# A PEER kernel on one core: every sixth row of the first gather stage multiplied by GpSimd and summed by ScalarE

## The chip, the cores and the metric

The kernel runs on one core of a Trainium2 chip. The metric is the device time of one execution in microseconds (us), lower is better; the number reported is the median of several runs.

## What is computed

Two transformer blocks, one behind the other, on 512 tokens of width 1024. The change lies in the last layer of the second block, a PEER layer: every token picks 16 experts in each of 8 heads, that is 128 rows of a table of 16384 rows. Of `u_tab` each chosen row is multiplied with the token and summed to one number (the first-table stage), which goes through a GELU and a gate; of `v_tab` the rows chosen are added up with these weights (the second-table stage).

```python
def block(xb):
    q = (xb @ w_query).reshape(TOKEN_BLOCK, P_HEADS, 2, P_HALF)
    s = jnp.einsum('thpk,hpnk->thpn', q, sub_keys).astype(jnp.float32)
    sv, si = lax.top_k(s, P_TOPK)
    ...
    fv, fpos = lax.top_k(cand, P_TOPK)
    eidx = jnp.take_along_axis(cidx, fpos, axis=-1)
    g = jax.nn.softmax(fv, axis=-1)
    u = u_tab[eidx]
    act = jax.nn.gelu(jnp.einsum('td,thkd->thk', xb, u).astype(jnp.float32), approximate=False)
    return jnp.einsum('thk,thkd->td', (g * act).astype(xb.dtype), v_tab[eidx])
```

## The kernel before

All five engines have a program of their own, written out in order by hand; semaphores named after steps (`dot`, `dn`, `vm`, ...) join them. The 512 tokens are four blocks `t` of 128, one token per partition. The part that matters runs from about 1063 us to the end, in the order of `STAGES`: U0, V0, U1, V1, V2, V3.

**A U stage** (first table) goes over k = 0 to 127. Row k is a tile of 128x1024 float32 (512 KB), one table row for each token of the block, fetched by an indirect DMA that GpSimd issues (`gather`, L2699). VectorE multiplies it with the tokens `h2[:, t, :]` and sums it in one instruction (`dot`, L2006), which puts one number per token into `act[:, t, k]` and frees the tile. Blocks 2 and 3 have no such stage: TensorE multiplies the whole first table with them (`dense`, L1113). It reads 128 panels of 512 KB (`ucols`), which SyncE loads into three buffers of `raw`; two panels (j even, j odd) fill a bank of PSUM, and ScalarE moves each pair to `Aj` (L2545). There are two such banks, so that pair p+2 waits until pair p is moved. `BESIDE` spreads other work over the k of a stage: in U0 `dense` 0 to 63 over all k, so that pair p is moved by ScalarE at k = 4p+3, and some of the top-16 searches of the other blocks (`topk`, VectorE) at k = 20 to 124.

**A V stage** (second table) gathers 128 rows of `v_tab` in the same way and TensorE multiplies four of them at a time by 32-column windows that hold the weights (L1177). It begins when U0's numbers are whole: ScalarE's GELU (L2600) over `act`, VectorE's product with the gates (L2121), a transpose and a copy (L2123), ScalarE's windows (L2590).

**The tiles** of the gathered rows are a ring that `gs` and `slot_at` fix beforehand. In U0 there are 12 of them from k = 24 on; from then on gather n (counted over all stages) takes the tile of gather n-12, and waits until that one was used (`gather_before`). In the trace the tiles carry the names of the buffers in which they lie: B2b, big, more, hres, raw. At gather 128 two more come.

The wait of an instruction holds up all that is queued behind it on its engine; GpSimd has nothing else to do in U0 than to issue the 128 gathers, then V0's.

Of the kernel before, what the change touches and what calls it, by code (L numbers as in the profile page):

```python
# [11 lines left out]
ALU = mybir.AluOpType  # L12
# [39 lines left out]
NB = 128  # L52
# [15 lines left out]
EARLY_DOTS = {4: (0, 2), 5: (2, 3), 6: (3, 6), 7: (6, 10), 8: (10, 14), 9: (14, 18)}  # L68
EARLY = 18

STAGES = (("U", 0), ("V", 0), ("U", 1), ("V", 1), ("V", 2), ("V", 3))
# [21 lines left out]
class Lane:  # L93
# [35 lines left out]
    "meta_r", "gl_d", "gl_z", "gl_k", "gl_r", "hn_r", "fin_r", "tk_f", "dn", "dv", "ex_b", "ex_a", "ex_i", "ex", "ex_p",  # L129
    "gw_t", "gw_c", "wn",   # L130
)
# [5 lines left out]
    ("sw_maps", ("sw_e", "sw_c", "sw_x")), ("df_maps", ("df_e", "df_c")), ("id_products", ("id_t", "w_t", "gw_t")),  # L137
    ("fin_sums", ("fin_m", "fin_o"))) for n in steps}


def build(nc, packs, rows, brows, x, meta, W, skT, ucols, utab, vtab, out):
    ctx = ExitStack()
    with ctx:
# [255 lines left out]
        at = Marks()  # L399
# [77 lines left out]
        def gather_before(st, t, k):  # L477

            n = follows[STAGES.index((st, t)) * NB + k]
            if n is None:  # L480
                return None
            ps, pt = STAGES[n // NB]
            return ("dot", pt, n % NB) if ps == "U" else ("vm", pt, n % NB // 4 * 4 + 3)

# [698 lines left out]
        def vector_program(e):  # L1183
# [923 lines left out]
            for st, t in STAGES:  # L2107
                if st == "U":
                    for k in range(NB):
                        if t and k == 0:  # L2110
                            finish(0)
                        if t and k == 40:
                            finish_out(0)
                        if t or k >= EARLY:
                            dot(t, k)
# [19 lines left out]
        def scalar_program(e):  # L2135
# [434 lines left out]
            def beside_gathers(st, t, i):  # L2570
                for what, a, z in pace(st, t, i):
                    for n in range(a, z):
# [7 lines left out]
                        else:  # L2580
                            ext(n)

            def windows(t, s):

# [8 lines left out]
            for st, t in STAGES:  # L2593
                if st == "U":
                    for k in range(NB):
                        if (t, k) == (0, 16):
                            weights(0)
                        beside_gathers(st, t, k)
                    A.wait_ge(*at["dot", t, 127])
                    e.activation(w_[:, t, :], act[:, t, :], ACT.Gelu).then_inc(*A.mark("gelu", t))  # L2600
# [9 lines left out]
        def gpsimd_program(e):  # L2610
# [83 lines left out]
            def gather(st, t, k, idx):  # L2694
                i, _ = gathered(st, t, k)
                before = gather_before(st, t, k)
                for m in (fresh[i] if before is None else (at[before],)):
                    G.wait_ge(*m)
                e.indirect_dma_start(gs[i], None, utab if st == "U" else vtab, bass.IndirectOffsetOnAxis(ap=idx, axis=0)  # L2699
                                     ).then_inc(sems[f"l_g{i}"], 16)  # L2700

            def rstd_out(t):
                G.wait_ge(*at["fin_m", t])
                power(sm[:, 8:9], sm[:, 0:1], 128, 1).then_inc(*G.mark("fin_r", t))

            for st, t in STAGES:
                for k in range(NB):
                    if (st, t, k) == ("U", 1, 32) or (t >= 2 and k == 40):
                        rstd_out(t - 1)
                    if st == "U":  # L2710
                        G.wait_ge(*at[decoded(t, k)])
                        if t and k >= BEHIND:
                            for what, a, z in pace("U", t, k - BEHIND):
                                if what == "dense" and z > a:
                                    G.wait_ge(*at["dn", z - 1])
                        gather(st, t, k, eid[:, t, k:k + 1])
                    else:
                        m, j = divmod(k, 4)
                        G.wait_ge(*at["id_c", t])
                        gather(st, t, k, eidT[:, t, 32 * j + m:32 * j + m + 1])  # L2720
# [195 lines left out]
```

## Time and profile before

| | us |
|---|---|
| median of 3 runs | 2274.78 |
| lowest and highest | 2274.34, 2276.41 |
| the profiled execution, its own time | 2275.85 |
| its span in the trace | 2274.1 |
| TensorE busy in the span | 1990.5 (88%) |
| VectorE busy | 1312.9 (58%) |
| GpSimd busy | 895.8 (39%) |
| ScalarE busy | 638.2 (28%) |

The page gives the span in 40 slices of 57 us. Its shares are averages over stages with different limits, so the stage that is changed, from 1063 us to about 1353 us, has to be read by itself, with the windows of that stretch, the order of time on one engine, and the waits. "Issue" ahead of a GpSimd instruction is time in which it waited for nothing that the trace shows.

### The profile page before, as it was taken

The page shows a single profiled execution, that of the slowest core. Times are in us where ns is not written, and L with a number is a line of the kernel's source. Part 1 is how long each engine was busy: PE and PEld are TensorE (multiplying, and loading weights), DVE is VectorE, ACT ScalarE, POOL GpSimd, SP SyncE. Part 2 cuts the span into 40 slices and gives each one's busy share as a digit, 9 for nine tenths or more (in the row PEclk, how much of TensorE's full clock was granted, in tenths as well). Part 3 has the DMA queues.
Part 4 walks back from the last instruction along what each step waited for, and adds up shares of the span by engine and source line. Part 5 has one row for each costly group of instructions (what it writes and reads, how often), then busy time and mean ns, then how long its engine had stood idle before and what let it go on. Part 6 is the DMA issues. An engine that isn't in the chain of part 4 may idle for free.

```text
span 2274.1 us, 31435 instructions
## 1 busy us (share of the span) xinstructions
PE 1990.5 (88%) x12481; PEld 1535.8 (68%) x12481; DVE 1312.9 (58%) x2926; ACT 638.2 (28%) x1077; POOL 895.8 (39%) x821
## 2 busy tenths in 40 slices
PE   9999989999999999889999988899889888755554
PEld 8786879898898787688888865568778555311111
DVE  4875467767446557765979887779866233300000
ACT  4335432322245333432111114441111244300000
POOL 0510000000000000011557657767667777777774
PEclk9999999999999999999999999999999999976777
DMA  5110244444321311024899999989999999999997
GB/s 205 59 38 23 108 159 187 183 185 185 112 93 47 106 62 56 9 85 162 315 348 414 415 415 392 379 339 416 403 409 418 419 418 417 416 416 417 417 416 308
DMA packets 147058, 589.52 MB, mean 259 GB/s; under 512 B 16336, under 2 KB 16464, under 8 KB 134368
## 3 DMA queue, kind: packets, MB, share of 16 engines
q0 software_dynamic: 110592, 402.70, 44.3%
q1 hardware_dynamic: 35136, 178.27, 20.6%
q10 hardware_dynamic: 1184, 6.53, 0.7%
q8 instruction: 100, 1.64, 0.3%
q14 instruction: 46, 0.38, 0.0%
HBM read 583.77 MB, written 3.67 MB: 258 GB/s over the span
## 4 chain that ended last, share of the span: by engine, by line
PE 25%; DVE 15%; POOL 11%; DMA 11%; issue 6%; ACT 1%; DVEq 0%; SPq 0%; POOLq 0%; ACTq 0%
PE ps L1113 6%; DVE cols L2006 5%; POOL big L2699 4%; PE ps L572 4%; DMA big<-vtab,big 4%; PE ps L574 4%; PE ps L573 4%; POOL Aj L2699 3%; PE ps L1177 3%; PE ps L1126 2%; DMA raw<-ucols 2%; DMA Aj<-vtab,big 2%; POOL more L2699 1%; POOL raw L2699 1%; POOL hres L2699 1%
## 5 line engine op out<-in xcount | busy, mean ns | idle before, releaser
L1113 PE MATMUL ps<-rowb,raw 128*128 128x256 f32 x2048 | 460.1, 385 | 19.1 <-DMA raw<-ucols 17.2
L1113 PEld LDWEIGHTS ps<-rowb,raw 128*128 128x128 f32 x2048 | 389.0, 192 | 87.5 <-issue 19.1
L2621 POOL TENSOR_TENSOR small<-small,cols 128x1 f32<-128x1 f32 (+3 forms) x33 | 28.7, 873 | 894.4 <-DVE small L1622 386.7
L1177 PE MATMUL ps<-big,cols 128*32 128x512 f32 x804 | 257.6, 712 | 47.0 <-DMA Aj<-vtab,big 18.2
L1177 PE MATMUL ps<-Aj,cols 128*32 128x512 f32 x484 | 195.6, 789 | 70.9 <-DMA big<-vtab,big 34.0
L2699 POOL DMA_INDIRECT big<-vtab,big x201 | 197.2, 981 | 75.2 <-issue 58.5
L2545 ACT ACTIVATE Aj<-ps 128x512 f32<-128x512 f32 x64 | 68.2, 1068 | 405.0 <-PE ps L1113 405.0
L572 PE MATMUL ps<-xhb,whb 128*128 128x512 f32 (+1 forms) x424 | 165.2, 390 | 8.9 <-issue 5.1
L2699 POOL DMA_INDIRECT big<-utab,cols x112 | 147.3, 1315 | 57.8 <-issue 29.3
L573 PE MATMUL ps<-xhb,wlb 128*128 128x512 f32 (+1 forms) x424 | 162.0, 382 | 0.0
L574 PE MATMUL ps<-xlb,whb 128*128 128x512 f32 (+1 forms) x424 | 161.5, 381 | 0.0
L2006 DVE CUSTOM_DVE_ANT_0 cols<-big 128x1024 bf16<-128x1024 f32 x112 | 135.5, 1226 | 36.8 <-DMA big<-utab,cols 31.6
L2078 DVE TENSOR_TENSOR cols<-ps,g2b 128x512 f32<-128x512 f32 x8 | 5.2, 688 | 254.2 <-PE ps L1177 254.0
L1126 PE MATMUL ps<-Aj,Ir 128*128 128x64 f32 x1024 | 141.1, 283 | 9.8 <-DVE cols L2059 8.0
L572 PE MATMUL ps<-whb,ah 128*128 128x256 f32 x512 | 146.0, 285 | 0.8 <-DVE al L1656 0.8
L573 PE MATMUL ps<-whb,al 128*128 128x256 f32 x512 | 143.9, 281 | 0.0
L574 PE MATMUL ps<-wlb,ah 128*128 128x256 f32 x512 | 143.8, 281 | 0.0
L2153 ACT ACTIVATE whb<-raw 128x2048 fp32r<-128x2048 f32 (+1 forms) x51 | 96.6, 1894 | 166.5 <-DMA raw<-ff 107.7
L2059 DVE TENSOR_TENSOR cols<-cols,ps 128x512 f32<-128x512 f32 x64 | 43.6, 688 | 170.0 <-PE ps L1126 170.0
L1221 DVE TENSOR_TENSOR wlb<-raw,whb 128x2048 fp32r<-128x2048 f32 (+1 forms) x51 | 115.9, 2272 | 40.4 <-ACT whb L2153 37.3
L1126 PEld LDWEIGHTS ps<-Aj,Ir 128*128 128x128 f32 x1024 | 129.8, 199 | 12.6 <-issue 9.4
L2556 ACT ACTIVATE Ir<-ps,cols 128x512 f32<-128x512 f32 x128 | 87.1, 681 | 157.8 <-PE ps L1126 149.5
(398 smaller groups left out, 4834.4 us busy)
## 6 DMA issues: line engine op xcount, KB each, us to landing
raw<-ucols SPq DMA_DIRECT2D x128, 512.0 KB, 6.8
raw<-ff SPq DMA_DIRECT2D x32, 1024.0 KB, 4.9
raw<-ada SPq DMA_DIRECT2D x24, 1024.0 KB, 4.8
raw<-w SPq DMA_DIRECT2D x23, 1024.0 KB, 4.8
raw<-wo SPq DMA_DIRECT2D x8, 1024.0 KB, 4.8
raw<-wq SPq DMA_DIRECT2D x8, 1024.0 KB, 4.9
hres<-x SPq DMA_DIRECT2D x8, 512.0 KB, 5.1
out<-hres SPq DMA_DIRECT2D x7, 512.0 KB, 11.2
```

Of the source, the lines that this page charges most:

```text
L572: e.matmul(o, lhsT=lh, rhs=rh, start=(k == 0), stop=False)
L573: e.matmul(o, lhsT=ll, rhs=rh, start=False, stop=False)
L574: ins = e.matmul(o, lhsT=lh, rhs=rl, start=False, stop=(k == n - 1))
L1113: ins = e.matmul(PS[b][:, c:c + 256], lhsT=un[j % NU][:, k, :], rhs=h2T[k // 4][:, k % 4, :], start=(k == 0), stop=(k == 7))
L1126: ins = e.matmul(PS[b][:, c:c + JC], lhsT=Ir[:, (g % 2) * 512 + q * 128:(g % 2) * 512 + (q + 1) * 128], rhs=Atd[:, 4 * g + q, :], start=Tr ...
L1177: ins = e.matmul(PS[hf][32 * j:32 * j + 32, :], lhsT=win[:, c0:c0 + 32], rhs=gs[i][:, hf * 512:(hf + 1) * 512], start=(m == 0), stop=(m == ...
L1221: e.tensor_tensor(lo, raw_of(n), hi.bitcast(F32), ALU.subtract).then_inc(*V.mark("lo", u))
L2006: e.tensor_tensor_reduce(out=junk[k % 3], in0=gs[i], in1=h2[:, t, :], scale=1.0, scalar=0.0, op0=ALU.mult, op1=ALU.add, accum_out=act[:, t ...
L2153: e.activation(hi, raw_of(n), ACT.Copy).then_inc(*A.mark("hi", u))
L2545: e.activation(Adt[:, jl:jl + 2, :], PS[2 + pair % 2][:, :].rearrange("p (j t) -> p j t", j=2), ACT.Copy).then_inc(*A.mark("dv", pair))
L2556: e.activation(one, PS[KEYS2[g % 2]][:, :], ACT.Abs, bias=pidx).then_inc(*A.mark("ex_a", r, g))
L2699: e.indirect_dma_start(gs[i], None, utab if st == "U" else vtab, bass.IndirectOffsetOnAxis(ap=idx, axis=0)).then_inc(sems[f"l_g{i}"], 16)
```

## The change

Eighteen of U0's rows, k = 23, 29, ..., 125 (`POOLED`), are no longer taken by VectorE's `dot`. GpSimd multiplies such a row with `h2[:, 0, :]` in place (`row_product`, L2718 of the changed kernel), and ScalarE then sums it with a Copy that has an accumulator, in place as well (`row_sum`, L2588). GpSimd's product of row k stands behind the issue of gather k+5 and waits for row k's landing; that of row 125 stands ahead of the issue of V0's gather 2. ScalarE's sum of row k stands at its k+8 and waits for the product. The gather that takes over the tile of such a row waits for ScalarE's sum (`row_s`) where it waited for VectorE's `dot`. ScalarE's sum of row 125 and a wait for it stand ahead of the GELU. The ring of tiles, the gathers and the rest are unchanged.

```diff
--- before.py
+++ after.py
@@ -67,6 +67,7 @@
 
 EARLY_DOTS = {4: (0, 2), 5: (2, 3), 6: (3, 6), 7: (6, 10), 8: (10, 14), 9: (14, 18)}
 EARLY = 18
+POOLED = tuple(range(23, 126, 6))
 
 STAGES = (("U", 0), ("V", 0), ("U", 1), ("V", 1), ("V", 2), ("V", 3))
 
@@ -127,7 +128,7 @@
     "gl_ex", "gl_el", "gl_sq", "gl_mix", "sw_e", "sw_c", "sw_x", "mx_hi", "csil", "ff_r", "ff_hi", "cv_u",
     "cv_s", "mg_a", "ml_b2", "lam_e", "hn_a", "ml_e", "df_e", "df_c", "o_hi", "tk_x", "gelu", "rstd",
     "meta_r", "gl_d", "gl_z", "gl_k", "gl_r", "hn_r", "fin_r", "tk_f", "dn", "dv", "ex_b", "ex_a", "ex_i", "ex", "ex_p",
-    "gw_t", "gw_c", "wn", 
+    "gw_t", "gw_c", "wn", "row_p", "row_s",
 )
 
 SHARED = {n: whole for whole, steps in (
@@ -135,7 +136,7 @@
     ("ml_products", ("ml_c", "ml_m", "ml_k", "ml_o")), ("df_products", ("df_s", "df_t", "df_o")),
     ("sw_sums", ("sw_b", "sw_m", "sw_p")), ("df_sums", ("df_m", "df_p", "df_h")), ("ml_sums", ("ml_d", "ml_w", "ml_h")),
     ("sw_maps", ("sw_e", "sw_c", "sw_x")), ("df_maps", ("df_e", "df_c")), ("id_products", ("id_t", "w_t", "gw_t")),
-    ("fin_sums", ("fin_m", "fin_o"))) for n in steps}
+    ("fin_sums", ("fin_m", "fin_o")), ("pool_rows", ("hn_r", "row_p")), ("act_rows", ("csil", "row_s"))) for n in steps}
 
 
 def build(nc, packs, rows, brows, x, meta, W, skT, ucols, utab, vtab, out):
@@ -480,7 +481,7 @@
             if n is None:
                 return None
             ps, pt = STAGES[n // NB]
-            return ("dot", pt, n % NB) if ps == "U" else ("vm", pt, n % NB // 4 * 4 + 3)
+            return ("row_s" if (ps, pt) == ("U", 0) and n % NB in POOLED else "dot", pt, n % NB) if ps == "U" else ("vm", pt, n % NB // 4 * 4 + 3)
 
         def pace(st, t, i):
 
@@ -2111,7 +2112,7 @@
                             finish(0)
                         if t and k == 40:
                             finish_out(0)
-                        if t or k >= EARLY:
+                        if t or k >= EARLY and k not in POOLED:
                             dot(t, k)
                         if (t, k) == (0, EARLY):
                             topk_end(0)
@@ -2580,6 +2581,12 @@
                         else:
                             ext(n)
 
+            def row_sum(k):
+
+                i, _ = gathered("U", 0, k)
+                A.wait_ge(*at["row_p", 0, k])
+                e.activation(gs[i], gs[i], ACT.Copy, accum_out=act[:, 0, k:k + 1]).then_inc(*A.mark("row_s", 0, k))
+
             def windows(t, s):
 
                 dst = win.rearrange("p (s m j c) -> p s j m c", s=2, m=2, j=4)[:, s % 2, :, :, 32]
@@ -2595,7 +2602,12 @@
                     for k in range(NB):
                         if (t, k) == (0, 16):
                             weights(0)
+                        if t == 0 and k - 8 in POOLED:
+                            row_sum(k - 8)
                         beside_gathers(st, t, k)
+                    if t == 0:
+                        row_sum(POOLED[-1])
+                    A.wait_ge(*A.last)
                     A.wait_ge(*at["dot", t, 127])
                     e.activation(w_[:, t, :], act[:, t, :], ACT.Gelu).then_inc(*A.mark("gelu", t))
                     continue
@@ -2699,6 +2711,12 @@
                 e.indirect_dma_start(gs[i], None, utab if st == "U" else vtab, bass.IndirectOffsetOnAxis(ap=idx, axis=0)
                                      ).then_inc(sems[f"l_g{i}"], 16)
 
+            def row_product(k):
+
+                i, landed = gathered("U", 0, k)
+                G.wait_ge(*landed)
+                e.tensor_tensor(gs[i], gs[i], h2[:, 0, :], ALU.mult).then_inc(*G.mark("row_p", 0, k))
+
             def rstd_out(t):
                 G.wait_ge(*at["fin_m", t])
                 power(sm[:, 8:9], sm[:, 0:1], 128, 1).then_inc(*G.mark("fin_r", t))
@@ -2714,8 +2732,12 @@
                                 if what == "dense" and z > a:
                                     G.wait_ge(*at["dn", z - 1])
                         gather(st, t, k, eid[:, t, k:k + 1])
+                        if t == 0 and k - 5 in POOLED:
+                            row_product(k - 5)
                     else:
                         m, j = divmod(k, 4)
+                        if t == 0 and NB + k - 5 in POOLED:
+                            row_product(NB + k - 5)
                         G.wait_ge(*at["id_c", t])
                         gather(st, t, k, eidT[:, t, 32 * j + m:32 * j + m + 1])
             rstd_out(NT - 1)
```

GpSimd's instructions around gathers 21 to 48. Each row is an instruction or a run of like ones ("x3"), with the steps that it waits for; `l_g3` is the landing of a row in tile 3, `act_rows` ScalarE's sum. Before:

```order
L2699 DMA big<-utab,cols 128x1024 [waits tk_s]
L2699 DMA big<-utab,cols 128x1024
L2699 DMA more<-utab,cols 128x1024 [waits dot] x2
L2699 DMA hres<-utab,cols 128x1024 [waits dot] x3
L2699 DMA B2b<-utab,cols 128x1024 [waits dot]
L2699 DMA raw<-utab,cols 128x1024 [waits dot,tk_e]
L2699 DMA big<-utab,cols 128x1024 [waits dot] x2
L2699 DMA more<-utab,cols 128x1024 [waits dot]
L2699 DMA big<-utab,cols 128x1024 [waits dot] x2
```

Now, from gather 24 to gather 36 or so:

```order
L2711 DMA big<-utab,cols 128x1024 [waits tk_s]
L2711 DMA big<-utab,cols 128x1024
L2711 DMA more<-utab,cols 128x1024 [waits dot] x2
L2711 DMA hres<-utab,cols 128x1024 [waits dot]
L2718 TENSOR_TENSOR more<-more,big 128x1024 [waits l_g3]
L2711 DMA hres<-utab,cols 128x1024 [waits dot] x2
L2711 DMA B2b<-utab,cols 128x1024 [waits dot]
L2711 DMA raw<-utab,cols 128x1024 [waits dot,tk_e]
L2711 DMA big<-utab,cols 128x1024 [waits dot] x2
L2718 TENSOR_TENSOR hres<-hres,big 128x1024 [waits l_g7]
L2711 DMA more<-utab,cols 128x1024 [waits act_rows]
L2711 DMA big<-utab,cols 128x1024 [waits dot] x2
```

The product of row 23 stands between gathers 28 and 29, that of row 29 between gathers 34 and 35, and gather 35 now waits for ScalarE's sum of row 23; from there the pattern of six gathers and a product repeats to row 125.

ScalarE's instructions over the same stage; L2545 (L2546 now) moves a pair of dense panels when TensorE is done with it (`dn`). Before:

```order
L2545 ACTIVATE Aj<-ps 128x2x256 [waits dn] x4
L2528 ACTIVATE cols<-cols 128x128 [waits tk_g]
L2545 ACTIVATE Aj<-ps 128x2x256 [waits dn] x24
L2528 ACTIVATE cols<-cols 128x128 [waits tk_g]
L2545 ACTIVATE Aj<-ps 128x2x256 [waits dn] x2
```

Now, from the stage's start to the sum of row 53:

```order
L2546 ACTIVATE Aj<-ps 128x2x256 [waits dn] x4
L2529 ACTIVATE cols<-cols 128x128 [waits tk_g]
L2546 ACTIVATE Aj<-ps 128x2x256 [waits dn] x3
L2588 ACTIVATE more,big<-more 128x1024 [waits pool_rows]
L2546 ACTIVATE Aj<-ps 128x2x256 [waits dn] x2
L2588 ACTIVATE hres,big<-hres 128x1024 [waits pool_rows]
L2546 ACTIVATE Aj<-ps 128x2x256 [waits dn]
L2588 ACTIVATE more,big<-more 128x1024 [waits pool_rows]
L2546 ACTIVATE Aj<-ps 128x2x256 [waits dn] x2
L2588 ACTIVATE hres,big<-hres 128x1024 [waits pool_rows]
L2546 ACTIVATE Aj<-ps 128x2x256 [waits dn]
L2588 ACTIVATE more,big<-more 128x1024 [waits pool_rows]
```

The sum of row 23 stands behind the move of pair 6, those of rows 29, 35, 41 and 47 behind pairs 8, 9, 11 and 12.

## Rows read from the trace of the kernel before

**Rows 1.** The page: span, and GB/s of the DMA engines in 40 slices.

```profile
span 2274.1 us, 31435 instructions
...
GB/s 205 59 38 23 108 159 187 183 185 185 112 93 47 106 62 56 9 85 162 315 348 414 415 415 392 379 339 416 403 409 418 419 418 417 416 416 417 417 416 308
```

**Rows 2.** Windows: stretch, length, busy us and instructions of each engine, clock, DMA share, GB/s.

```profile
1112.00:1150.00 38.00, 37.59 (x174) 32.56 (x175) 30.12 (x85) 5.51 (x7) 18.70 (x14) 1.00 0.85 307
1150.00:1175.00 25.00, 24.85 (x121) 21.57 (x121) 19.39 (x57) 3.19 (x3) 15.87 (x14) 1.00 0.97 360
1175.00:1350.00 175.00, 168.19 (x779) 143.93 (x777) 157.10 (x424) 25.08 (x25) 121.67 (x96) 1.00 1.03 415
...
1375.00:1475.00 100.00, 88.44 (x748) 57.58 (x749) 78.85 (x288) 47.50 (x82) 72.44 (x73) 0.91 0.99 381
```

**Rows 3.** GpSimd in order of time: start us, length us; gathers 35, 37, 41, 47, 125.

```profile
1152.10 0.94 POOL L2699 DMA_INDIRECT more<-utab,cols  x1 [0.30 <-issue]
...
1159.76 1.68 POOL L2699 DMA_INDIRECT big<-utab,cols  x1 [5.47 <-DVE big L2006]
...
1166.79 1.99 POOL L2699 DMA_INDIRECT hres<-utab,cols  x1 [0.30 <-issue]
...
1175.56 1.07 POOL L2699 DMA_INDIRECT more<-utab,cols  x1 [0.31 <-issue]
...
1323.94 0.97 POOL L2699 DMA_INDIRECT hres<-utab,cols  x1 [0.30 <-issue]
```

**Rows 4.** DMA issues at 1150-1156, then 1176-1190, then 1320-1327: median us to landing.

```profile
big<-utab,cols POOLq DMA_INDIRECT x3, 8.4
...
more<-utab,cols POOLq DMA_INDIRECT x3, 12.1
...
hres<-utab,cols POOLq DMA_INDIRECT x3, 15.6
```

**Rows 5.** ScalarE in order of time: moves of pairs 6, 8 and 9 of dense panels.

```profile
1163.09 1.08 ACT L2545 ACTIVATE Aj<-ps 128x512 f32<-128x512 f32 x1 [6.84 <-PE ps L1113]
...
1177.73 1.08 ACT L2545 ACTIVATE Aj<-ps 128x512 f32<-128x512 f32 x1 [6.68 <-PE ps L1113]
1185.09 1.08 ACT L2545 ACTIVATE Aj<-ps 128x512 f32<-128x512 f32 x1 [6.28 <-PE ps L1113]
```

**Rows 6.** Groups of instructions: GpSimd's product early on, ScalarE with a sum, VectorE's dot.

```profile
L2656 POOL TENSOR_TENSOR big<-big 128x1024 f32<-128x1024 f32 x7 | 21.8, 3116 | 29.7 <-PE ps L681 28.4 <-ACT big L2236 1.3
L2164 ACT ACTIVATE big<-hres 128x1024 f32<-128x1024 f32 x4 | 4.2, 1056 | 2.3 <-DMA hres<-x 2.1
L2164 ACT ACTIVATION_READ_ACCUMULATOR big<-hres 128x1 f32 x4 | 0.7, 186 | 0.0
L2006 DVE CUSTOM_DVE_ANT_0 cols<-big 128x1024 bf16<-128x1024 f32 x38 | 45.6, 1225 | 5.5 <-DMA big<-utab,cols 2.6
```

**Rows 7.** Order of time in the first block: GpSimd products beside VectorE.

```profile
64.56 3.46 POOL L2656 TENSOR_TENSOR big<-big 128x1024 f32<-128x1024 f32 x1 [1.26 <-ACT big L2236]
...
114.58 2.38 POOL L2656 TENSOR_TENSOR big<-big 128x1024 f32<-128x1024 f32 x1 [8.65 <-PE ps L681]
...
64.52 1.23 DVE L1375 TENSOR_TENSOR big<-big 128x1024 f32<-128x1024 f32 x1 [3.22 <-ACT big L2236]
...
114.51 0.22 DVE L1353 TENSOR_TENSOR big<-big,cols 128x64 f32<-128x64 f32 x1
114.76 2.28 DVE L1355 TENSOR_TENSOR big<-big 128x64 f32<-128x64 f32 x1
```

**Rows 8.** Order of time, U0's end: last dot, table load and GELU, first wait for V0's rows.

```profile
1345.04 1.22 DVE L2006 CUSTOM_DVE_ANT_0 cols<-B2b,big 128x1024 bf16<-128x1024 f32 x1
1351.31 1.28 ACT L2600 ACT_TABLE_LOAD   x1
1352.61 0.31 ACT L2600 ACTIVATE big<-big 128x128 f32<-128x128 f32 x1
...
1363.13 0.62 PE L1177 MATMUL ps<-more,cols 128*32 128x512 f32 x2 [2.19 <-DMA hres<-vtab,big]
```

## Prediction

> **What bounds the kernel now.** I read the page's line of GB/s first [rows 1]. From slice 21 on it stands at 414 to 419 in most slices, whatever engine is busy: the gathers of 512 KB and the `ucols` panels come as fast as this core gets data. The page alone would mislead about VectorE, so the windows of the changed stage come next [rows 2]. Until 1175 us the transfers run at 307 and 360 GB/s, from 1175 to 1350 us at 415, in V0 (1375 to 1475) at 381. In the long stretch VectorE is busy 157.1 of 175 us, which looks like a bound, but it uses rows no faster than they land. The landing times say the same [rows 4]: 8.4 us after the issue at 1150, 12.1 at 1176, 15.6 at 1320. The rows stand in a queue that grows; an issue that is up to some 7 us late at the end costs nothing, while a transfer engine that idles once costs its idle time for good, because nothing behind it has slack of that size.
>
> GpSimd needs the third look. Between 1175 and 1350 us it is busy 121.7 us with 95 gathers (the row's 96th lies over the edge), 1.28 us each, and 0.30 us of issue lies ahead of each [rows 2, 3]: 1.58 us per gather. From gather 47 (1175.56) to gather 125 (1323.94) the kernel takes 148.4 us for 78 rows, 1.90 us per row, or **11.4 us for six**. Six issues cost 6 x 1.58 = 9.5 us. So GpSimd has 1.9 us to spare in six rows, and the change puts a product of 128x1024 float32 into each six.
>
> **What is removed.** Eighteen dots of VectorE, 1.225 us each [rows 6]: 22 us. VectorE isn't what the rows wait for while the transfers are full, so this buys nothing from 1175 us on. Before that only rows 23 and 29 could help. I put the gain at 0.
>
> **What is added on GpSimd.** The nearest row is the product of two 128x1024 float32 tiles in the first block: 3.12 us on average over seven [rows 6], 2.38 us for the shortest and 3.46 us for the longest [rows 7]. The rows show why it varies: the one that starts at 64.56, just behind a VectorE product of 1.23 us, takes 3.46 us, 1.08 more than the one at 114.58. And the other way: behind that one a VectorE instruction of 128x64, whose like takes 0.22 us just before it, takes 2.28 us. The two engines wait for each other. So VectorE may lose up to 2.1 us by each product and be no less busy than before (18 x 2.1 = 38 us lost against 22 saved); that is hidden as long as rows come one per 2 us and VectorE needs 1.2 us and its searches for each. U0's dots read two tiles as these do and keep VectorE nine tenths busy, so the mean of 3.12 us is nearer than the shortest. Six issues and a product are 9.5 + 3.1 = **12.6 us**, against 11.4. The ends are 9.5 + 2.4 = 11.9 and 9.5 + 3.5 = 13.0.
>
> The Trainium skill has the rule behind this ("SBUF — State Buffer", section "Who interferes with whom"): a VectorE instruction with two inputs in SBUF and a GpSimd instruction that reads SBUF exclude each other, and the second to come waits until the first is finished. The trace agrees (3.46 and 2.28 us above). By the rule taken strictly, with a dot always under way, each product would take the long end, and the sum below would end 5 us later; by a price without any such wait it would end 9 us earlier.
>
> **The product's own wait.** Row k must have landed when GpSimd has issued gather k+5, five issues or about 8 us later. At today's 12 to 16 us to landing it would wait, so the queue shrinks until rows land some 9 us after their issue, as at 1150 (8.4 us) [rows 4]. The lead of 7 us that the queue has built up is thus gone, and with it the cover for late issues.
>
> **What is added on ScalarE.** Eighteen sums of 1.06 + 0.19 = 1.24 us [rows 6]: 22 us on an engine busy 25 of 175 us, hidden by TensorE's 7 us per pair. But where they stand matters. The sum of row 23 is behind the move of pair 6, which ends at 1163.09 + 1.08 = 1164.2 [rows 5]. Gather 35, which takes row 23's tile, was issued at 1152.10 [rows 3] and can now go at 1164.2 + 1.3 = 1165.5 at the earliest, 13.4 us later. Everything that GpSimd has behind it waits too. Today GpSimd stands still for 5.5 us ahead of gather 37 anyway, at 1159.76, so the stream loses about 8 us. Gather 41 waits for row 29's sum behind pair 8: 1178.8 + 1.3 = 1180.1, against 1166.8. Gather 47 would be let go by row 35's sum at 1186.2 + 1.3 = 1187.5, but the product of row 41 is later: it lands at 1180.1 + 8.5 = 1188.6, GpSimd is then done with gather 46 at 1189.6, multiplies until 1192.8. So gather 47 goes at **1192.9**, not at 1175.6, and from here GpSimd's own sum is the later one.
>
> **The sum.** From gather 47 to gather 125 there are 13 sixes: 1192.9 + 13 x 12.6 = 1356.7, where today it is 1323.9. Row 125 lands 9 us later, at 1365.7; today at 1323.9 + 15.6 = 1339.5. GpSimd has issued four more gathers by 1364.3, multiplies from 1365.7 to 1368.8, and ScalarE sums until 1370.1. Gather 127 goes 3.2 us behind 125 at 1359.9, lands at 1368.9, and its dot ends at 1370.1; the table load for the GELU, which stands behind that wait, ends at 1371.4. Today the GELU runs at 1352.61 [rows 8]. It comes **18.8 us later**. (Today the last dot is over at 1346.3 and the GELU waits 5 us for the dense pairs; that slack is in the difference.)
>
> What is late next is V0. Today TensorE first waits for a row of V0 until 1363.13, that of gather 139, which came 14 issues behind gather 125 [rows 8]; now gathers 130 and on are issued only after 1368.8, some 1.3 us apart, and that row lands near 1388. V0's first four rows of windows are late by 19 to 25 us. V0 has some slack later (381 of 415 GB/s for 100 us, 8 us in all, rows 2), of which a part is given back. I take 20 us for V0 as a whole, and carry it to the end, since the later stages run at 415 to 419 GB/s.
>
> The profiled execution has a span of 2274.1 us and 1.75 us around it (2275.85), and lies 1.07 us above the median of 2274.78. So 2274.1 + 20 + 1.75 - 1.07 = 2294.8; I say **2295**.
>
> **The rivals.**
> *GpSimd keeps pace.* Issues might be quicker, since VectorE, which they wait for at times (1.07 to 1.99 us against 0.94, rows 3), has less to do. With 0.94 + 0.30 per issue and 2.4 per product six rows take 9.8 us, under 11.4. Then only the opening counts: about 8 us of idle transfers, and 2283. Against it: GpSimd's own products block VectorE and the issues today average 1.28. Chance 0.21.
> *The period is longer.* If the landing and not the issues sets it, 9 + 3.5 + 0.5 for waits = 13.0, and with VectorE held up by every product 13.5: 13 x 0.9 = 12 us more, about 2306. Chance 0.15.
> *No difference.* The queue's lead (7 us) and V0's slack (8 us) swallow a small delay. It would need both the fast period and a free opening. About 2276. Chance 0.10.
> *Faster.* VectorE is the real bound of U0 from 1112 to 1175 us, where GpSimd waits for its dots and transfers run at 307 and 360 GB/s, and its relief lets the queue fill earlier. Only two of the moved rows lie there, so the price is 2 x 1.225 = 2.5 us, and at most the 3 us or so by which dots trail landings at U0's end come on top: 2270. It decides only if gather 35 isn't held up, which the order of ScalarE's program speaks against. Chance 0.05.
> The forecast itself has 0.49.
>
> **How the numbers follow.** A measurement of this kernel can tell 0.2% (4.5 us) from no change. Slower by more: 0.49 + 0.20 + 0.15 = 0.84 (a hundredth of the case in which GpSimd keeps pace falls under the bound); the same 0.11; faster 0.05. The range takes the forecast with both ends of its period (11.9: 9 us less, 13.0: 5 us more), GpSimd keeping pace, and the near part of the longer period: 2280 to 2307. Left out are the cases of no difference and faster and the far end.
>
> **What would show it.** Right: gather 35 issued near 1165, behind ScalarE's sum of row 23; GpSimd's products at 2.9 to 3.5 us; about 12.6 us from one product to the next; time to landing at 8 to 10 us all through U0, and GB/s below 400 from 1175 to 1360; dots behind products that take over 2 us; the GELU near 1371. Wrong: products 11.4 us apart and 415 GB/s as today would mean that GpSimd keeps pace; a GELU before 1355 would mean that nothing is lost. A later stage that gives back more than a few us would also break the sum.

## The result, and the profile after

The changed kernel takes 2293.76 us (median of 4 runs, 2290.58 to 2298.64); the kernel before, run beside it, 2275.6. The ratio is 1.0083, with a 95% interval of 1.0069 to 1.0098: 0.83% slower (18.2 us by these medians). The prediction was 2295. The profiled execution has a span of 2293.3 us against 2274.1.

The same windows as in [rows 2], now of the changed kernel (stretch, length, busy us and instructions of each engine, clock, DMA share, GB/s):

```profile
1112.00:1150.00 38.00, 34.22 (x153) 29.28 (x153) 29.04 (x79) 4.91 (x6) 17.58 (x13) 0.96 0.79 287
1150.00:1175.00 25.00, 25.00 (x122) 22.11 (x121) 17.90 (x44) 4.39 (x6) 10.93 (x9) 1.00 0.68 241
1175.00:1350.00 175.00, 161.69 (x742) 138.48 (x741) 145.38 (x373) 38.56 (x54) 144.68 (x102) 0.98 1.01 399
1350.00:1375.00 25.00, 15.92 (x60) 12.72 (x59) 17.05 (x37) 2.57 (x5) 16.52 (x14) 0.75 0.83 286
1375.00:1475.00 100.00, 84.15 (x690) 51.84 (x690) 76.12 (x297) 46.84 (x81) 72.69 (x73) 0.90 1.01 395
```

The loss is there to see before any engine is looked at. From 1150 to 1175 us the transfers run at 241 GB/s and not at 360, from 1175 to 1350 at 399 and not at 415, and from 1350 to 1375 at 286. VectorE is busy 145.4 of 175 us, 11.7 less than before; GpSimd 144.7, 23.0 more.

The next rows are GpSimd's in order of time around gathers 34 to 36, and 118 to 119 (start us, length us), those of [rows 3]:

```profile
1154.52 0.98 POOL L2711 DMA_INDIRECT big<-utab,cols  x1 [0.30 <-issue]
1155.52 2.37 POOL L2718 TENSOR_TENSOR hres<-hres,big 128x1024 f32<-128x1024 f32 x1
1170.11 1.61 POOL L2711 DMA_INDIRECT more<-utab,cols  x1 [12.22 <-ACT more L2588]
...
1336.40 0.94 POOL L2711 DMA_INDIRECT big<-utab,cols  x1 [0.30 <-issue]
1337.36 2.35 POOL L2718 TENSOR_TENSOR hres<-hres,big 128x1024 f32<-128x1024 f32 x1
1339.86 1.79 POOL L2711 DMA_INDIRECT more<-utab,cols  x1 [0.16 <-issue]
```

Gather 35 waits 12.2 us for ScalarE's sum of row 23 and goes at 1170.11. Later such waits shrink: 4.0 us ahead of gather 41, 1.6 ahead of gather 53, 0.4 ahead of gather 65, and none from there to the end of U0. In V0 gather 133, which takes the tile of row 119, waits 5.1 us more. Gathers 41, 47 and 125 go at 1184.34, 1195.94 and 1350.65.

ScalarE in order of time, at that place and at the end of U0; before, the same stretch had [rows 5] and [rows 8]:

```profile
1167.84 1.07 ACT L2546 ACTIVATE Aj<-ps 128x512 f32<-128x512 f32 x1 [6.75 <-PE ps L1114]
1168.70 1.06 ACT L2588 ACTIVATE more<-more 128x1024 f32<-128x1024 f32 x1
...
1345.73 0.31 ACT L2529 ACTIVATE cols<-cols 128x128 f32<-128x128 f32 x1 [16.91 <-DVE cols L1990]
1345.95 1.89 ACT L2546 ACTIVATE Aj<-ps 128x512 f32<-128x512 f32 x2
...
1374.69 1.02 ACT L2546 ACTIVATE Aj<-ps 128x512 f32<-128x512 f32 x1 [4.92 <-PE ps L1114]
1375.52 1.05 ACT L2588 ACTIVATE hres<-hres 128x1024 f32<-128x1024 f32 x1
...
1376.67 1.28 ACT L2612 ACT_TABLE_LOAD   x1
1377.97 0.31 ACT L2612 ACTIVATE big<-big 128x128 f32<-128x128 f32 x1
```

The sum of row 23 stands right behind the move of pair 6, as its place in the order says. At the end, ScalarE waits 16.9 us with an exponential of the gates for VectorE, which comes to it late; two pairs of dense panels (28 and 29) wait behind it for their move, and TensorE behind them. TensorE then waits two times more, 3.6 and 5.1 us, for VectorE's search:

```profile
1347.01 6.18 PE L1114 MATMUL ps<-rowb,raw 128*128 128x256 f32 x16 [9.29 <-ACT Aj L2546]
...
1362.38 0.45 PE L1097 MATMUL ps<-cols 128*128 128x128 f32 x1 [5.10 <-DVE big L2035]
1362.61 12.04 PE L1114 MATMUL ps<-rowb,raw 128*128 128x256 f32 x48
```

Up to pair 27 the moves are at most 7.0 us later than before; pair 28 is 19.2 us late and the last pair 24.4 us (1374.69, before at 1350.27). The last dot is over at 1367.8, so it is the last pair that sets the GELU, which runs at 1377.97, 25.4 us later than in [rows 8]. In the kernel before it is the last pair too. The wait for the same exponential was shorter there:

```profile
1326.50 0.31 ACT L2528 ACTIVATE cols<-cols 128x128 f32<-128x128 f32 x1 [7.71 <-DVE cols L1989]
```

GpSimd's products, by tile (min/median/max in ns, first and last start us):

```profile
L2718 POOL TENSOR_TENSOR more<-more,big x9: 2357/2520/2760, 1128.9 to 1347.9; 128x1024 f32<-128x1024 f32 x9
L2718 POOL TENSOR_TENSOR hres<-hres,big x9: 2346/2357/2470, 1155.5 to 1357.4; 128x1024 f32<-128x1024 f32 x9
```

VectorE's dots and the search's wide product between 1112 and 1380 us, as groups (busy us, mean ns | idle ahead of them and what ended it); the 20 dots from the two other tiles, not shown, average 1.22 us:

```profile
L2007 DVE CUSTOM_DVE_ANT_0 cols<-big 128x1024 bf16<-128x1024 f32 x38 | 58.3, 1553 | 10.9 <-DMA big<-utab,cols 8.5
L2007 DVE CUSTOM_DVE_ANT_0 cols<-hres,big 128x1024 bf16<-128x1024 f32 x21 | 30.7, 1468 | 9.8 <-DMA hres<-utab,cols 8.8
L2007 DVE CUSTOM_DVE_ANT_0 cols<-more,big 128x1024 bf16<-128x1024 f32 x21 | 28.1, 1340 | 7.2 <-DMA more<-utab,cols 5.7 <-DVE big L2007 0.5
...
L1936 DVE TENSOR_TENSOR cols<-cols,small 128x2048 bf16<-128x2048 bf16 x3 | 9.7, 3243 | 0.1
```

GpSimd's product is never held up by much (2.35 to 2.76 us); VectorE is: 10 of its 100 dots take over 2 us, where before none of 117 took over 1.23. Against 1.225 us in [rows 6] its dots lose 38 x 0.33 + 21 x 0.24 + 21 x 0.12 = 20.1 us, and the search's product 3 x 0.95 = 2.9. **VectorE has 22 us of dots less, and the work that is left to it takes 23 us more.**

### The profile page after: what moved, and what is told of

It is laid out like the page before. It is cut to its first block, busy times and chain, and to the rows that moved or that the text cites. A ratio compares the mean times of both kernels' runs of the same rounds, so it can differ in the third digit from the quotient of the medians.

```text
span 2293.3 us, 31452 instructions
## 1 busy us (share of the span) xinstructions
PE 1996.6 (87%) x12481; PEld 1540.9 (67%) x12481; DVE 1315.7 (57%) x2890; ACT 655.4 (29%) x1113; POOL 933.6 (41%) x839
## 4 chain that ended last, share of the span: by engine, by line
PE 25%; POOL 13%; DVE 13%; DMA 10%; issue 6%; ACT 2%; DVEq 0%; SPq 0%; POOLq 0%; ACTq 0%
PE ps L1114 7%; POOL big L2711 5%; POOL Aj L2711 4%; DVE cols L2007 4%; PE ps L573 3%; PE ps L575 3%; PE ps L574 3%; PE ps L1178 3%; DMA raw<-ucols 2%; PE ps L1127 2%; DMA more<-utab,cols 2%; DMA Aj<-vtab,big 1%; POOL more L2711 1%; DMA big<-vtab,big 1%; POOL hres L2711 1%
## 5 line engine op out<-in xcount | busy, mean ns | idle before, releaser
L2546 ACT ACTIVATE Aj<-ps 128x512 f32<-128x512 f32 x64 | 67.9, 1067 | 390.0 <-PE ps L1114 390.0
L2007 DVE CUSTOM_DVE_ANT_0 cols<-big 128x1024 bf16<-128x1024 f32 x112 | 148.2, 1337 | 41.8 <-DMA big<-utab,cols 37.0
L2711 POOL DMA_INDIRECT big<-utab,cols x112 | 139.1, 1242 | 48.7 <-issue 28.7
L2154 ACT ACTIVATE whb<-raw 128x2048 fp32r<-128x2048 f32 (+1 forms) x51 | 96.6, 1894 | 168.2 <-DMA raw<-ff 109.3
L1178 PEld LDWEIGHTS ps<-Aj,cols 128*32 128x32 f32 x484 | 35.6, 131 | 142.5 <-issue 137.6
```

Of the source, the lines that this page charges most:

```text
L1178: ins = e.matmul(PS[hf][32 * j:32 * j + 32, :], lhsT=win[:, c0:c0 + 32], rhs=gs[i][:, hf * 512:(hf + 1) * 512], start=(m == 0), stop=(m == ...
L2007: e.tensor_tensor_reduce(out=junk[k % 3], in0=gs[i], in1=h2[:, t, :], scale=1.0, scalar=0.0, op0=ALU.mult, op1=ALU.add, accum_out=act[:, t ...
L2154: e.activation(hi, raw_of(n), ACT.Copy).then_inc(*A.mark("hi", u))
L2546: e.activation(Adt[:, jl:jl + 2, :], PS[2 + pair % 2][:, :].rearrange("p (j t) -> p j t", j=2), ACT.Copy).then_inc(*A.mark("dv", pair))
```

## Experiments

Two costs stood side by side after the change: the tiles are let go late because of where the sums stand in ScalarE's program (the order), and GpSimd's products take time on GpSimd and hold up VectorE (the toll). In the expectations, theory A is that the order is the larger of the two, theory B that it is the products, and theory C, from the second round on, that both count. The runs went to several chips, and each ratio is to the kernel before on the same chip, so ratios are compared below and not medians; "GELU at" and "span" are of the profiled execution.

| run | what | median us | ratio (95%) | GELU at | span |
|---|---|---|---|---|---|
| before | | 2273.8 to 2275.6 | 1 | 1352.6 | 2274.1 |
| after | the change | 2293.8 | 1.0083 (1.0069 to 1.0098) | 1378.0 | 2293.3 |
| e1 | sums earlier | 2286.7 | 1.0061 (1.0044 to 1.0077) | 1365.4 | 2281.7 |
| e2 | products alone | 2298.8 | 1.0109 (1.0092 to 1.0126) | 1377.2 | 2295.1 |
| e3 | sums alone | 2282.9 | 1.0034 (1.0020 to 1.0048) | 1365.4 | 2281.0 |
| e4 | 18 dots gone | 2272.8 | 0.9995 (0.9986 to 1.0005) | 1351.4 | 2271.5 |
| e5 | rows from 29 | 2288.8 | 1.0065 (1.0048 to 1.0081) | 1371.7 | 2286.6 |
| e6 | rows from 71 | 2282.4 | 1.0031 (1.0017 to 1.0045) | 1361.6 | 2280.3 |
| e8 | half a product | 2284.6 | 1.0048 (1.0031 to 1.0064) | 1368.9 | 2283.5 |
| e9 | memset for the product | 2283.4 | 1.0040 (1.0026 to 1.0054) | 1364.7 | 2283.8 |
| e10 | memset, sums earlier | 2278.1 | 1.0017 (1.0008 to 1.0027) | 1364.0 | 2279.7 |
| e11 | before, exponential earlier | 2274.8 | 1.0004 (0.9995 to 1.0013) | 1355.9 | 2272.4 |
| e12 | best form of the change | 2282.1 | 1.0033 (1.0019 to 1.0046) | 1362.7 | 2282.2 |
| e13 | memset, all sums early | 2273.8 | 0.9999 (0.9990 to 1.0007) | 1352.3 | 2271.9 |

**Relief of VectorE by itself.** The 18 dots are left out and nothing takes their place. (Each diff below is cut to the lines that matter.)

```diff
-                        if t or k >= EARLY:
+                        if t or k >= EARLY and k not in POOLED:
                             dot(t, k)
```

> The kernel before without the 18 dots, and nothing in their place: these 18 numbers per token stay 0, and such a tile is free when its row has landed. It is the most that relief of VectorE can bring. If the transfers are the bound of the stage: 2271 to 2276 us. If VectorE is (22 us of dots gone): 2255 to 2265 us.

2272.83 us, ratio 0.9995 (0.9986 to 1.0005): at most 0.14% of gain. This is the most that the change could have brought with both its costs at nothing. From 1175 to 1350 us VectorE is busy 138.4 us and no longer 157.1, the transfers run at the same 415 GB/s, and TensorE is busy 169.3 us of the 175 (before: 168.2):

```profile
1175.00:1350.00 175.00, 169.28 (x782) 144.64 (x780) 138.44 (x390) 25.96 (x26) 107.93 (x95) 1.00 1.03 415
```

So VectorE isn't the bound. Which of the other two is, the run doesn't say: the transfers are full and TensorE is hardly ever idle, and here too the last dense pair sets the GELU (moved at 1349.09). No run parts them.

**The late release alone.** All dots stay with VectorE, GpSimd has no products, and ScalarE's sums stand where the change has them, behind the row's dot; they write to a spare column.

```diff
-                A.wait_ge(*at["row_p", 0, k])
-                e.activation(gs[i], gs[i], ACT.Copy, accum_out=act[:, 0, k:k + 1]).then_inc(*A.mark("row_s", 0, k))
+                A.wait_ge(*at["dot", 0, k])
+                A.wait_ge(*A.last)
+                e.activation(gs[i], gs[i], ACT.Copy, accum_out=spare[:, 0:1]).then_inc(*A.mark("row_s", 0, k))
```

> The kernel before, with all of VectorE's dots and without GpSimd's products, and ScalarE's 18 sums added at the places of the change (k+8), behind the dot of that row; the tile's next gather waits for the sum. It keeps the late release of the tiles alone. Theory A: gather 35 goes at 1165 and not at 1152; GpSimd then catches up, as it has 1.9 us to spare in six rows, but the transfers were idle: 2282 to 2287 us. Theory B: 2275 to 2278 us.

2282.85 us, 0.34% slower, as theory A had it. Gather 35 goes at 1163.94, gather 41 at 1178.18. No dot is longer than 1.3 us here, and yet ScalarE has the same long wait at the end of U0, with the dense pairs behind it:

```profile
1335.90 0.31 ACT L2530 ACTIVATE cols<-cols 128x128 f32<-128x128 f32 x1 [17.07 <-DVE cols L1991]
```

Up to pair 27 the pairs are moved no later than before, and the last one 11.5 us later. Rows that come late are enough to make VectorE late for the exponential.

**The products alone.** All dots stay, no sums; the product of a used tile stands ahead of the gather that takes it over.

```diff
+                if follows[STAGES.index((st, t)) * NB + k] in POOLED:
+                    e.tensor_tensor(gs[i], gs[i], h2[:, 0, :], ALU.mult).then_inc(*G.mark("row_p", 0, k))
+                    G.wait_ge(*G.last)
```

> The kernel before, with all of VectorE's dots, and GpSimd's 18 products added just ahead of the gather that takes over the tile, so that they wait for the dot and for nothing else. No sums on ScalarE. It keeps GpSimd's load and its effect on VectorE, without the wait for ScalarE. Theory A: the queue's lead of 7 us covers most of a period of 11.9 for 11.4 us, so 2277 to 2284 us. Theory B: 2290 us and over.

2298.75 us, 1.09% slower, more than the change itself, as theory B had it. Theory A missed this one: it took the products for nearly harmless. With all its dots and the toll on top VectorE is busy 167.8 of 175 us, never waits for a row's landing in that stretch, and has become the bound:

```profile
1175.00:1350.00 175.00, 154.17 (x712) 132.07 (x711) 167.75 (x385) 23.55 (x23) 142.13 (x97) 0.96 0.98 382
```

and of its waits between 1112 and 1400 us (us in all, times, the longest) this one:

```profile
ACT cols L2529 <- DVE cols L1990: 30.5, 1, 30.5
```

ScalarE waits 30.5 us for VectorE ahead of the exponential, with the dense pairs behind it. So the products can't be priced on top of all the dots. In the change VectorE has 22 us of dots less, and from 1175 to 1350 us it waits 24.3 us for landings, so it isn't the bound there. The run also puts each product straight ahead of the gather that needs the tile, which the change doesn't; what that adds isn't parted from the rest.

**The change with the sums earlier in ScalarE's order.** Row 23's sum at k = 12, row 29's at 20, and so on.

```diff
-                        if t == 0 and k - 8 in POOLED:
-                            row_sum(k - 8)
+                        for r in POOLED:
+                            if t == 0 and SUM_AT[r] == k:
+                                row_sum(r)
```

with `SUM_AT = {k: k - 11 + min(2 * n, 19) for n, k in enumerate(POOLED)}`.

> The change, with ScalarE's sums moved forward in its order: that of row 23 stands at k = 12 (behind the move of pair 2) and not at k = 31 (behind pair 6), row 29 at k = 20, row 35 at 28, and so on until the place is the same as in the change from row 77 on (k+8). All else as in the change (2293.8 us). Theory A (the order of ScalarE's program makes the opening loss: gather 35 waits until 1170): gather 35 goes near 1157 and the kernel takes 2281 to 2286 us. Theory B (GpSimd's products take the time, the order costs nothing): 2291 to 2295 us.

2286.67 us, between the two expectations: 1.0061 against 1.0083, with intervals that overlap a little. Gather 35 goes at 1156.30, as theory A had it. The order counts, and by itself it isn't all. (The places are those of the change from row 83 on, not from row 77.)

**Fewer rows.** The change with 17 rows, from 29 on, and then with 10, from 71 on.

```diff
-POOLED = tuple(range(23, 126, 6))
+POOLED = tuple(range(29, 126, 6))
```

```diff
-POOLED = tuple(range(23, 126, 6))
+POOLED = tuple(range(71, 126, 6))
```

> The change with 17 rows, 29 to 125: row 23 goes back to VectorE. Its product ran beside the search's 128x2048 multiply, which took 5.14 us and not 2.29, and gather 35 waited for its sum. Theory C (the loss is made of an opening, set by the first one or two rows, and of a toll of each product on VectorE): gather 41 waits for row 29's sum near 1178, the opening is some 5 us shorter: 2286 to 2291 us. If the opening hangs on no single row: 2292 to 2295 us as in the change.

> The change with 10 rows, 71 to 125. The stage's opening, until the transfers are full, is as before. Theory C: no opening; the rows' lead of 7 us covers the later gathers' first delay, and the toll on VectorE is 10 x 1.3 = 13 us: the exponentials of the gates come late and hold up the last dense pairs: 2279 to 2285 us. If only the opening cost time: 2274 to 2278 us.

Rows from 29: 2288.76 us. By the medians row 23 alone costs 0.2%, more than its share of 0.83/18, though the two intervals overlap; gather 47 goes at 1188.81 and not at 1195.94, and the GELU comes 6.3 us earlier without it. Its product ran beside the wide product of the search, which took 5.14 us and not 2.29, at a time when VectorE is on the path. Without it that search product is back at its length:

```profile
L1936 DVE TENSOR_TENSOR cols<-cols,small 128x2048 bf16<-128x2048 bf16 x3 | 6.9, 2294 | 0.1
```

Rows from 71: still 0.31% slower although the opening is as before (gather 47 at 1173.93). So the opening isn't all of the loss either.

**Half a product, and a memset in its place.** The order of all programs stays as in the change.

```diff
-                e.tensor_tensor(gs[i], gs[i], h2[:, 0, :], ALU.mult).then_inc(*G.mark("row_p", 0, k))
+                e.tensor_tensor(gs[i][:, 0:512], gs[i][:, 0:512], h2[:, 0, 0:512], ALU.mult).then_inc(*G.mark("row_p", 0, k))
```

```diff
-                e.tensor_tensor(gs[i], gs[i], h2[:, 0, :], ALU.mult).then_inc(*G.mark("row_p", 0, k))
+                e.memset(gs[i], 0.5).then_inc(*G.mark("row_p", 0, k))
```

> The change with GpSimd's product over 512 of the 1024 columns (half of the multiplication is left out; ScalarE still sums all). The order of all programs is as in the change, the product half as long. If the time of the products and their toll on VectorE count (theory C): six rows need 10.7 us and not 11.9, VectorE loses half, only the opening by ScalarE's order is left, 8 us as in the run with the sums alone: 2282 to 2287 us. If the order is all: 2291 to 2295 us.

> The change with a memset of the tile by GpSimd in place of the product (the 18 rows' numbers become constants). A memset of 128x1024 took 0.95 us in the trace of before, about what half a product takes, but it reads nothing. If VectorE is held up by GpSimd's reads: dots stay at 1.23 us each, VectorE has its 22 us back, and the kernel takes 2280 to 2284 us, a few us less than with half a product. If GpSimd's time alone counts: the same as half a product.

2284.56 and 2283.37 us. The dots' mean goes from 1553 ns in the change to 1328 with half products:

```profile
L2007 DVE CUSTOM_DVE_ANT_0 cols<-big 128x1024 bf16<-128x1024 f32 x38 | 49.9, 1328 | 15.4 <-DMA big<-utab,cols 13.2
```

and to 1229 with the memset (0.95 us, which writes the tile and reads nothing):

```profile
L2007 DVE CUSTOM_DVE_ANT_0 cols<-big 128x1024 bf16<-128x1024 f32 x37 | 44.9, 1229 | 14.0 <-DMA big<-utab,cols 11.8
```

The memset holds VectorE up not at all (no dot is longer than 1.3 us). In time the two runs can't be told apart (1.0048 and 1.0040, with intervals that overlap), so a small toll seems to cost little; that is argued, not shown. But from the memset to the whole product the kernel loses 0.43%, some 10 us, and the intervals don't overlap. That is the price of the products in the change. With the sums moved forward the same step costs 0.44% (1.0017 in the table against 1.0061).

The traces say where most of it arises. Against the memset run, gather 47 goes 7.9 us later in the change (1195.94 for 1188.04) and gather 125 10.8 us later (1350.65 for 1339.81). The first part is the product of row 23: in the run without it gather 47 goes at 1188.81. After that GpSimd's own time and VectorE's lengthened dots both change with the product, and no run parts these two.

**The order, without the toll.** The memset again, with the sums moved forward; first to the places of the run with earlier sums, where row 59's sum stands at k = 60 and from row 83 on each sum 8 rows behind its row; then with the later ones forward too, so that from row 59 on the sum of row k stands at k.

```diff
-SUM_AT = {k: k - 11 + min(2 * n, 19) for n, k in enumerate(POOLED)}
+SUM_AT = {k: k - 11 + min(2 * n, 11) for n, k in enumerate(POOLED)}
```

> The change with a memset by GpSimd in place of the product (the 18 rows' numbers become constants) and with ScalarE's sums moved forward in its order. Theory C: it takes away both costs, the hold by ScalarE's order and the toll of GpSimd's reads on VectorE, and nothing of the loss should be left: 2273 to 2278 us. If there is a third cost (GpSimd's wait for the landing of row k behind gather k+5, which empties the queue of transfers): 2279 to 2283 us.

> The run with the memset and the early sums again, with the sums from row 59 on moved forward too: row k's sum stands at k and not at k+1 to k+8, where gathers had still waited 22.6 us in all for ScalarE. (The 18 rows' numbers are constants, as there.) If these late holds are what was left of the loss (3.5 us): 2273 to 2276 us. If it is GpSimd's own wait for the landing of row k behind gather k+5 (23.6 us in all): 2277 to 2279 us, as there.

2278.07 us, then 2273.82 us with a ratio of 0.9999 (0.9990 to 1.0007). In the first, gathers still waited 22.6 us for ScalarE, all of it at gathers that take over the tiles of row 59 and later ones; in the second they don't, and the whole loss is gone. The wait of ScalarE for the exponential goes with it: 16.2 us in the memset run, 12.3 in the first of these two, 4.3 in the second. Two waits of the second run's GpSimd (us in all, times, the longest):

```profile
POOL hres L2722 <- DMA hres<-utab,cols: 16.2, 8, 4.1
POOL more L2722 <- DMA more<-utab,cols: 15.2, 6, 3.5
```

and its GELU in order of time:

```profile
1352.26 0.31 ACT L2616 ACTIVATE big<-big 128x128 f32<-128x128 f32 x1
```

GpSimd waits 31.4 us in all for the landing of row k behind gather k+5, and it costs nothing here: 414 GB/s from 1175 to 1350 us, as before. Gather 125 goes 4.9 us later than before, and the GELU no later. From the memset at the change's places (1.0040) to this run (0.9999) only the places of ScalarE's sums differ: **0.41%, or 9.3 us, is the order.** The whole product with all sums this early wasn't run; by the step from memset to product above it would stay some 0.4% slower than the kernel before, which is an estimate.

**Two tries for a faster kernel.** VectorE waits 5.84 us in the opening of the kernel before for ScalarE's exponential at k = 16, with gather 31 behind it. In the first run this one line is moved in the kernel before; in the second it stands beside the early sums and the 17 rows from 29 on.

```diff
-                        if (t, k) == (0, 16):
+                        if (t, k) == (0, 12):
                             weights(0)
```

> The kernel before with one line moved: ScalarE's exponential of the first block's gates stands at k = 12 of the first stage, not at k = 16, that is behind the move of dense pair 2 and not of pair 3. In the trace of before VectorE waits 5.84 us for it (until 1142.57) with the rows' dots queued behind, and GpSimd 7.7 us for one of those dots, while the transfers idle. If an idle transfer in the opening is paid in full, as the sums' order showed: gather 31 goes near 1140 and not at 1145, and the kernel takes 2268 to 2272 us. If the opening's slack is given back later: 2274 us.

> The change with 17 rows (29 to 125), the sums moved forward in ScalarE's order and the exponential of the gates at k = 12: the best form of the change that the runs so far point to. Theory C: what is left is the toll of the products on VectorE and on the gathers, some 6 to 8 us, less 3 to 5 us of the exponential: 2275 to 2280 us. If the products cost nothing once the order is right: 2268 to 2272 us, as without them.

2274.78 us (1.0004) and 2282.11 us (1.0033). The second is the best form of the change that was run, and it missed its expectation of 2275 to 2280 us. The first did what it should at its place: gather 31 goes at 1140.86, not at 1145.07. Then VectorE stands still for longer at the next wait, for scores that TensorE makes behind its dense panels:

```profile
1157.15 0.50 DVE L1875 MAX8 big<-ps 128x8 f32<-128x128 f32 x2 [10.37 <-PE ps L1074]
```

In the trace of before the same wait is 4.65 us and ends at 1155.64; gather 41 goes at 1168.30 against 1166.79. The first wait had hidden part of the second. No version that beats the kernel before came out of this, and the run without the 18 dots fits: VectorE's time is worth nearly nothing in this stage. The exponential at the end of U0, behind which pairs 28 and 29 stand, was not moved in any run.

## Why the prediction was right

The direction and the opening came by the mechanism forecast. The end of U0 didn't, and that the time came within 1.2 us is luck: errors of 6 to 13 us cancel.

- **Transfers are the bound, relief of VectorE buys nothing.** The second half is shown by the run without the dots (0.9995). The first is only half of it: TensorE with its dense panels is busy 168.2 of 175 us before, and its last pair sets the GELU in every run. It is the path that decides at the end of U0, and the sum has it only as 5 us of slack.
- **The opening.** Gather 35 was put at 1165.5, behind row 23's sum behind pair 6. The mechanism held (12.2 us of wait for ScalarE); it came at 1170.1, because the moves were 4.7 us late themselves. The first product had held up the search's wide product by 2.9 us, and with it TensorE and pair 3 (moved at 1146.22, before at 1141.38). In the memset run it is moved at 1140.49, and gather 35 goes at 1164.38, near the forecast. Gather 47: 1192.9 forecast, 1195.9 measured.
- **The product** was mis-sized: 3.12 us taken, 2.43 us measured (43.7 us for 18). The mean of the first block's rows holds waits behind VectorE; here VectorE did nearly all the waiting. I had named this toll (up to 38 us) and called it hidden. It measured 23 us on VectorE. Of row 23's product it was not hidden, since it made the opening some 7 us later. What the toll of the other 17 costs, beside GpSimd's own time, isn't parted.
- **Six rows** take (1350.65 - 1195.94) / 13 = 11.9 us, the low end of the range given, not 12.6. As forecast, GpSimd's own time sets it: its waits for others add up to 2.3 us in these 13 sixes. Gather 125 came 6 us earlier than forecast (1350.7 for 1356.7).
- **The wait for the landing.** Landing took 8 to 9 us through the middle of U0, as forecast. But I took the emptied queue for a lost cover; in the run with the memset and all sums early, where landing took 11 to 12 us, the wait cost nothing. The lead was also larger than the 7 us read from three rows: between 1250 and 1290 us landing took 18.5 to 19.4 us before.

```profile
hres<-utab,cols POOLq DMA_INDIRECT x6, 8.3
big<-utab,cols POOLq DMA_INDIRECT x6, 8.9
```

  (the change, issues from 1250 to 1290 us.)
- **The end of U0.** The GELU was forecast at 1371.4, set by row 125 and the last dot; it came at 1378.0, set by the last dense pair. The last dot ended at 1367.8. The step that was missed is the chain rows late, VectorE late, exponential late on ScalarE, pairs 28 and 29 not moved, TensorE idle 9.3 us and then 8.7 us more for VectorE's search. It doesn't take the toll: with the memset ScalarE waits 16.2 us at that place, with the sums alone 17.1, and in both the last pair is over 11 us late.
- **V0** was to give back little. The GELU is 25.4 us late, the end 19.2. That is 6.2 us given back, more than the few us which I had said would break the sum. In the table every late run gets 2 to 7 us back in this way (span less GELU, against the 921.5 us of before), and otherwise the end follows the GELU.
- **The signs.** Met: gather 35 behind row 23's sum, landing at 8 to 9 us, 399 GB/s from 1175 to 1350 and 286 behind it, dots over 2 us. Not met: products of 2.9 to 3.5 us (2.35 to 2.76), 12.6 us from product to product (11.9), the GELU near 1371 (1378.0).

So the errors cancel. Gather 125 came 6.0 us earlier than in the sum (1350.7, not 1356.7), the way from it to the GELU took 27.3 us and not 14.7, and the stages behind the GELU gave back 6.2 us where the sum had added 1.2: -6.0 + 12.6 - 7.4 is -0.8 us.

On who waits for whom the trace agrees with the Trainium skill ("SBUF — State Buffer", section "Who interferes with whom") in most pairs: the one that comes second waits until the first is finished. A dot that starts while a product runs ends about 1.1 us behind the product; a product that starts at least 0.67 us behind a dot took up to 0.4 us more than the shortest. But in four of the 18 products the VectorE instruction was recorded first, by 0.04 to 0.61 us, and it still waited for GpSimd. The longest dot is one of them:

```profile
1356.83 4.04 DVE L2007 CUSTOM_DVE_ANT_0 cols<-big 128x1024 bf16<-128x1024 f32 x1
...
1357.43 2.35 POOL L2718 TENSOR_TENSOR hres<-hres,big 128x1024 f32<-128x1024 f32 x1
1359.94 1.79 POOL L2711 DMA_INDIRECT raw<-vtab,big  x1 [0.16 <-issue]
```

The wide product of the search is another (it starts at 1128.30, 0.61 us ahead of GpSimd's first product, and takes 5.14 us). Why these waited stays open; that the profile's times on GpSimd are rough may be part of it. This case adds what it means for a pair of a slow and a fast engine: GpSimd's product of 2.4 us was lengthened by 0.4 at most, single dots of VectorE went from 1.2 to as much as 4.0 us, and a memset of the same tile lengthened none. What the sum should have charged is the wait on VectorE's side and the dense pairs behind a late VectorE.

## What to carry to other kernels

Ask first what an engine's relief is worth with its work simply left out; here one such run says 0.05%, at most 0.14%, and moving the work elsewhere can't bring more. Work put on a third engine inherits that engine's place in its own program: 18 sums of 1.2 us each, on an engine that was idle most of the time, cost 9 us of kernel time by standing behind the wrong waits. A product on GpSimd beside two-input VectorE work took from VectorE what it was to save. And look for the instruction behind which other work is queued: in the runs with the sums alone and with the memset the dense pairs were on time until one exponential of 0.3 us that waited for late rows held them up.

## What was not expected of the hardware

- 18 GpSimd products of 128x1024 float32 that read two tiles took 2.35 to 2.76 us each and lengthened VectorE's work by 23 us, 1.3 us each; half products (128x512, 1.33 to 1.48 us on average) lengthened the dots of the largest group from 1.23 to 1.33 us and the search's product from 2.29 to 2.88; memsets of 0.95 us lengthened nothing (1.229 us).
- The gather issued just behind a product mostly took 1.79 us where a free one takes 0.94 us. Each of these ends some 0.85 us behind a VectorE dot that was still running (in the lines above, the dot ends at 1360.87 and the gather at 1361.73), and in the runs with earlier sums a gather behind a product with no dot beside it took 0.98. Over the stage gathers averaged 1.25 us, near the 1.28 of before; in the run without the 18 dots it was 1.15.
- About six gathers of 512 KB in flight kept the transfers as full as about ten did (an estimate from the time to landing, 11 to 12 us against 18.5 to 19.4 between 1250 and 1290 us, at 1.9 us per row; 415 GB/s in both): in the run with the memset and all sums early GpSimd waited for landings 31.4 us in all and the kernel lost nothing.
